# First key and value groups inside the first norm, sub keys turned in the second norm, context pairs read from the banks

**Trace summary.** The page is one execution under the profiler, slowest core; times in us unless marked ns, Lnnn a source line. Parts: engine busy times, 40 slices in busy tenths (PEclk is TensorE's granted clock), DMA queues, the critical chain, the costliest instruction groups (busy, mean ns, idle before and its releaser), DMA issues. The chain is left out here.

```text
span 3738.4 us, 28411 instructions
## 1 busy us (share of the span) xinstructions
PE 3090.4 (83%) x9458; PEld 1504.2 (40%) x9458; DVE 1916.9 (51%) x4302; ACT 801.3 (21%) x2176; POOL 1024.9 (27%) x938
## 2 busy tenths in 40 slices
PE   6989898999987777777777777799989987777776
PEld 4444554444442232232222222444558663232222
DVE  1474333111267667676766765355341257676654
ACT  2354332100211111111111111234231021111111
POOL 0011221000024444444444444110220004444443
PEclk8999999999999999999999999999999999999999
DMA  5113513221249999999999999522524429999997
GB/s 200 36 37 105 194 68 130 73 90 56 71 181 421 421 421 418 417 412 417 412 421 413 408 421 421 226 61 93 212 78 130 144 85 422 422 419 421 418 420 329
DMA packets 226888, 985.57 MB, mean 264 GB/s; under 512 B 18883, under 2 KB 71029, under 8 KB 128437
## 3 DMA queue, kind: packets, MB, share of 16 engines
q0 software_dynamic: 113792, 815.86, 53.0%
q1 hardware_dynamic: 110928, 167.26, 13.3%
q10 hardware_dynamic: 2020, 0.62, 0.1%
HBM read 982.64 MB, written 1.05 MB: 263 GB/s over the span
## 5 line engine op out<-in xcount | busy, mean ns | idle before, releaser
L1058 PE MATMUL banks<-ring,arena 128*128 128x512 f32 x1840 | 871.0, 618 | 286.7 <-ACT arena L1439 286.6
L1058 PE MATMUL banks<-arena 128*128 128x512 f32 x1232 | 585.8, 619 | 215.2 <-ACT arena L1439 215.2
L1928 DVE SCALAR_TENSOR_TENSOR arena<-ring,arena 128x1024 f32<-128x1024 f32 x460 | 559.5, 1225 | 359.8 <-DMA ring<-in_peer_uv,arena 355.9
L557 POOL DMA_INDIRECT ring<-in_peer_uv,arena x460 | 525.1, 1141 | 613.2 <-PE banks L1058 593.8
L557 POOL DMA_INDIRECT arena<-in_peer_uv,arena x308 | 350.3, 1137 | 1209.3 <-POOLq L623 778.6
L1058 PEld LDWEIGHTS banks<-ring,arena 128*128 128x128 f32 x1840 | 340.5, 194 | 815.4 <-ACT arena L1439 463.3
L1439 ACT ACTIVATE arena<-ident,arena 128x128 f32<-128x128 f32 x768 | 266.3, 394 | 1588.3 <-DVE arena L1935 1588.3
L706 PE MATMUL banks<-hT,ring 128*128 128x512 f32 (+1 forms) x1536 | 527.9, 498 | 2.9 <-ACTq L1451 2.9
L1928 DVE SCALAR_TENSOR_TENSOR arena<-arena 128x1024 f32<-128x1024 f32 x308 | 375.4, 1225 | 277.1 <-DMA arena<-in_peer_uv,arena 275.5
L1058 PEld LDWEIGHTS banks<-arena 128*128 128x128 f32 x1232 | 228.8, 195 | 567.7 <-ACT arena L1439 304.5
L706 PEld LDWEIGHTS banks<-hT,ring 128*128 128x128 f32 x1536 | 291.0, 191 | 218.4 <-issue 196.6
(11 more groups left out here) (233 smaller groups left out, 2590.3 us busy)
## 6 DMA issues: line engine op xcount, KB each, us to landing
ring<-in_w_mod SPq DMA_DIRECT2D x24, 2048.0 KB, 12.5
ring<-in_w_in SPq DMA_DIRECT2D x34, 1024.0 KB, 5.4
ring<-in_w_in SPq DMA_DIRECT2D x16, 2048.0 KB, 8.0
ring<-in_w_pq SPq DMA_DIRECT2D x8, 2048.0 KB, 7.9
ring<-in_w_oc SPq DMA_DIRECT2D x8, 1024.0 KB, 7.9
ring<-in_w_out SPq DMA_DIRECT2D x4, 2048.0 KB, 7.7
ring<-in_peer_uv,arena POOLq DMA_INDIRECT x460, 13.6
arena<-in_peer_uv,arena POOLq DMA_INDIRECT x308, 13.6
```

The source lines that it names most:

```text
L557: pool.indirect_dma_start(out=slots[k % R], out_offset=None, in_=table, in_offset=bass.IndirectOffsetOnAxis(ap=e["idx"][:, i, k % PK:k % P ...
L1058: last = nc.tensor.matmul(bank[i % 2 + 2 * c][:, :], e["diag"][:, g % DB, :], slots[k % R][:, D + 512 * c:D + 512 * (c + 1)], start=(k % P ...
L1928: v.scalar_tensor_tensor(out=e["junk"][:, g % 2, :], in0=slots[(g - first) % R][:, 0:D], scalar=1.0, in1=e["tok"][:, i, :], op0=ALU.mult, ...
```

**Old kernel.**

| | before |
|---|---|
| time, median of 3 runs | 3743.22 us (3741.79 to 3745.89) |
| the profiled execution's own time, and its span | 3740.23 us, 3738.4 us |
| TensorE matmul busy | 3090.4 us (83%) |
| VectorE busy | 1916.9 us (51%) |
| ScalarE busy | 801.3 us (21%) |
| GpSimd busy | 1024.9 us (27%) |
| read from HBM | 982.64 MB, 263 GB/s over the span |
| expert matmuls (L1058), 1840 + 1232 | 871.0 + 585.8 us busy |
| gathers of expert rows, 460 + 308 | 13.6 us each from issue to landing |

**Computes.**

```python
def _dense_attention(q, k, v, sink):          # context tokens, layer 0 only
    s = jnp.einsum('bqgrd,bkgd->bgrqk', ...).astype(jnp.float32) * dh ** -0.5
    if sink is not None:                      # branch A has a sink logit for each head, branch B none
        s = jnp.concatenate([s, s_sink], axis=-1)
    p = jax.nn.softmax(s, axis=-1)[..., :L].astype(v.dtype)
    return jnp.einsum('bgrqk,bkgd->bqgrd', p, v).reshape(B, L, H * dh)

def _peer(h, p):                              # blocks of 128 tokens
    q = _rmsnorm((xb @ p['w_pq']).reshape(PEER_BLOCK, PEER_HEADS, 2, PEER_HALF), p['pq_g'])
    s = jnp.einsum('tphd,phnd->tphn', q, p['sub_keys']).astype(jnp.float32)
    ...                                       # top 16 x top 16, top 16 of the sums: idx, g
    act = jax.nn.gelu(jnp.einsum('td,tpkd->tpk', xb, u_tab[idx]), approximate=False)
    return jnp.einsum('tpk,tpkd->td', g * act, v_tab[idx])

def _layer(x, ctx, c_act, cctx_act, p, cos, sin, last):
    h = _modulate(x, p['norm1'], sh1, sc1)
    hc = _modulate(ctx, p['norm1'], csh1, csc1)
    y, yc = _token_mixers(h, hc, p, cos, sin, last)   # proj = h @ w_in, three mixers, merge
    x = x + g1 * y
    h2 = _modulate(x, p['norm2'], sh2, sc2)
    if last:
        return x + g2 * _peer(h2.reshape(B * S, D), p).reshape(B, S, D), ctx
    ...                                       # the context tokens too, in layer 0
```

**Patch.** In norm1 TensorE runs the four key and value groups of attnA (`token_group` with 256 columns) between the turns and after the last one; attnA no longer starts with them. Their evictions stay where they were, at the start of attnA on ScalarE. In norm2 TensorE turns the sub keys ahead of the norm's turns (`sub_key_turns`); the pick no longer starts with it. In attnA and attnB the steps of context tiles (`i >= LT`, layer 0 alone) take the maximum on VectorE from the banks, ScalarE reads the banks for the exponentials, and the scores of the second step after wait for these exponentials. In attnA the sink enters the maximum and the sum by small operations of their own. Blank lines and unchanged context are cut from the diff.

```diff
@@ -405,7 +405,7 @@
                 qT=a(4 * NT * P).rearrange("p (c t) -> p c t", c=4),
                 mask=a(LT * SEQ).rearrange("p (t k) -> p t k", t=LT),
                 PT=a(2 * 2 * 512).rearrange("p (b s k) -> p b s k", b=2, s=2),
-                nmax=a(NT * 8), rsum=a(NT * 8), rinv=a(NT * 8),
+                nmax=a(NT * 8), rsum=a(NT * 8), rinv=a(NT * 8), sink_exp=a(NT * 8), nsink=a(8),
                 ss=a(NT * 16).rearrange("p (t h) -> p t h", t=NT),
             )
             if br == 1:
@@ -652,12 +652,20 @@
                     pe.wait_ge(S["evac_" + engine], count)
                 return group_bank(n, j)
-            def token_group(n, j, i):
+            def sub_key_turns(n):
+                for j in range(4):
+                    b = open_group(n, j)
+                    for c in range(4):
+                        last = nc.tensor.transpose(b[:, P * c:P * (c + 1)], slot_view(n)[:, 4 * j + c, :], ident[:, :])
+                    last.then_inc(S["group_done"], 1)
+            def token_group(n, j, i, w=512):
                 sv = slot_view(n)
                 b = open_group(n, j)
                 for k in range(KC):
-                    m = nc.tensor.matmul(b[:, 0:512], hT[:, k, P * i:P * (i + 1)], sv[:, k, 0:512],
+                    m = nc.tensor.matmul(b[:, 0:w], hT[:, k, P * i:P * (i + 1)], sv[:, k, 0:w],
                                          start=(k == 0), stop=(k == KC - 1))
                 m.then_inc(S["group_done"], 1)
@@ -732,6 +740,9 @@
                 elif kind in ("norm1", "norm2"):
                     a = arena_norm()
                     turns = norm_turns(kind, l)
+                    ahead = RUN_UNITS[r + 1][0]
+                    if kind == "norm2":
+                        sub_key_turns(ahead)
                     for p, (i, back) in enumerate(turns):
                         ready = max(p - 1, turns.index((i, False)) + 1 if back else 0)
                         if not back:
@@ -746,12 +757,20 @@
                                 last = nc.tensor.transpose(bank[4 + 2 * (p % 2) + half][:, P * c:P * (c + 1)],
                                                            src, ident[:, :])
                             last.then_inc(S["norm_T"], 1)
+                        if kind == "norm1" and p >= 2:
+                            token_group(ahead, p - 2, p - 2, 256)
+                    if kind == "norm1":
+                        for i in range(NT - 2, NT):
+                            pe.wait_ge(S["norm_dve"], at("norm_dve", i + 1))
+                            pe.wait_ge(S["norm_act"], at("norm_act", i + 1))
+                            token_group(ahead, i, i, 256)
                 elif kind in ("attnA", "attnB"):
                     br = 0 if kind == "attnA" else 1
                     a = arena_attn(br)
                     kw = 128 if br == 0 else 512
                     kc = kw // P
-                    tokens_major(units[0], 256 if br == 0 else 512, NT)
+                    if br == 1:
+                        tokens_major(units[0], 512, NT)
                     if br == 0:
                         tokens_major(units[1], 512, nq)
                         tokens_major(units[2], 512, NT)
@@ -785,6 +804,8 @@
                         lo = 0 if i < LT else SEQ
                         if m >= 2:
                             pe.wait_ge(S["score_max"], at("score_max", m - 1))
+                            if PAIRS[l][m - 2][0] >= LT:
+                                pe.wait_ge(S["probs"], at("probs", m - 1))
                         for side in range(2):
                             rows = slice(HD * side, HD * (side + 1))
                             last = nc.tensor.matmul(bank[2 + 2 * (m % 2) + side][:, lo:SEQ + CTX],
@@ -993,13 +1014,6 @@
                 elif kind == "pick":
                     a = arena_peer()
                     us, upq = units[0], units[1:]
-                    sv = slot_view(us)
-                    for j in range(4):
-                        b = open_group(us, j)
-                        for c in range(4):
-                            last = nc.tensor.transpose(b[:, P * c:P * (c + 1)], sv[:, 4 * j + c, :], ident[:, :])
-                        last.then_inc(S["group_done"], 1)
-
                     def score(gr):
                         n, j = upq[gr // 4], gr % 4
                         pe.wait_ge(S["evac_act"], GROUPS[UNITS[n]["at"][j]][1])
@@ -1221,6 +1235,17 @@
                         i, c = PAIRS[l][m]
                         lo, hi = 0 if i < LT else SEQ, 513 if br == 0 else 512
                         act.wait_ge(S["score_max"], at("score_max", m + 1))
+                        if i >= LT:
+                            b, n = bank_pair(2 + 2 * (m % 2)), 8 * i + 2 * c
+                            if br == 0:
+                                nc.scalar.activation(a["sink_exp"][:, n:n + 2], a["sink_exp"][:, n:n + 2], ACT.Exp)
+                            for side in range(2):
+                                last = nc.scalar.activation(a["S"][:, m % NS, side, SEQ:512], b[:, side, SEQ:512],
+                                                            ACT.Exp, bias=a["nmax"][:, n + side:n + side + 1],
+                                                            scale=HD ** -0.5,
+                                                            accum_out=a["rsum"][:, n + side:n + side + 1])
+                            last.then_inc(S["probs"], 1)
+                            return
                         for side in range(2):
                             n = 8 * i + 2 * c + side
                             sc = a["S"][:, m % NS, side, lo:hi]
@@ -1708,6 +1733,19 @@
                         n = 8 * i + 2 * c
                         sc, b = a["S"][:, m % NS, :, :], bank_pair(2 + 2 * (m % 2))
                         dve.wait_ge(S["scores"], at("scores", m + 1))
+                        if i >= LT:
+                            link(v.tensor_reduce(a["rinv"][:, n:n + 2], b[:, :, SEQ:512], AX.X, ALU.max))
+                            if br == 0:
+                                pairs = [z.rearrange("p (s c) -> p s c", s=2)[:, :, c] for z in (a["nsink"], sink[:, :])]
+                                link(v.scalar_tensor_tensor(out=a["nmax"][:, n:n + 2], in0=a["rinv"][:, n:n + 2],
+                                                            scalar=-HD ** -0.5, in1=pairs[0],
+                                                            op0=ALU.mult, op1=ALU.min))
+                                last = v.tensor_tensor(a["sink_exp"][:, n:n + 2], a["nmax"][:, n:n + 2], pairs[1], ALU.add)
+                            else:
+                                last = v.tensor_scalar(a["nmax"][:, n:n + 2], a["rinv"][:, n:n + 2], -HD ** -0.5, None,
+                                                       ALU.mult)
+                            last.then_inc(S["score_max"], 1)
+                            return
                         if m >= NS:
                             dve.wait_ge(S["probs_T"], at("probs_T", m - NS + 1))
                         if i < LT:
@@ -1726,12 +1764,17 @@
                         i, c = PAIRS[l][m]
                         lo, n = 0 if i < LT else SEQ, 8 * i + 2 * c
                         dve.wait_ge(S["probs"], at("probs", m + 1))
+                        if br == 0 and i >= LT:
+                            link(v.tensor_tensor(a["rsum"][:, n:n + 2], a["rsum"][:, n:n + 2],
+                                                 a["sink_exp"][:, n:n + 2], ALU.add))
                         link(v.reciprocal(a["rinv"][:, n:n + 2], a["rsum"][:, n:n + 2]))
                         for side in range(2):
                             sc = a["S"][:, m % NS, side, lo:512]
                             last = v.tensor_scalar(sc, sc, a["rinv"][:, n + side:n + side + 1], None, ALU.mult)
                         last.then_inc(S["probs_scaled"], 1)
+                    if br == 0:
+                        link(v.tensor_scalar(a["nsink"], sink[:, :], -1.0, None, ALU.mult))
                     nm = len(PAIRS[l])
                     score_max(0)
                     for m in range(nm):
```

**Outcome.** Run time stayed within half a per cent, down by 0.23%.

The changed kernel takes 3735.61 us (median of 19 runs, 3729.95 to 3743.95), the kernel before 3744.8 us (19 runs). The ratio over all runs is 0.9977 with a 95% interval of 0.9971 to 0.9984, which is 8.6 us less (6.0 to 10.9); the two medians alone differ by 9.2 us. The forecast was 3735 us.

What follows compares the result with a forecast made beforehand. Most of the span is expert retrieval waiting for gathered rows; where the change acts, TensorE sets the pace, with VectorE beside it in attention pairs. 2.7 + 1.2 + 3 + 1.6 = 8.5 us of 3743.2 gives 3735 us, range 3729 to 3742.

Steps and rivals of the forecast that it cites:

- First norm, layer 0: Key and value groups behind the norm's turns: TensorE ends near 67.0 us, next projection at 68.3 against 71.0, 2.7 us saved.
- First norm, layer 1: Same move of the key and value groups in layer 1, where the restart costs less: an estimated 1.2 us saved.
- Second norm: Sub keys' transposes (1.97 us in the pick) turned ahead in idle TensorE time: 1.5 us a layer, 3 us.
- Context pairs: 16 pairs in layer 0 lose a 0.68 us copy; sink operations and waiting scores return most: 0.1 us each, 1.6 us.
- The way to slower: Context pairs' bank loop: 3.2 us a pair instead of 2.11, 16 pairs lose 17 us, time 3752; slower 0.05.
- the bound of 0.2%: Whole kernel: 8.5 us saved of 3743.2 lies close to it; faster 0.50, within 0.2% 0.45, slower 0.05.

**Why the prediction was right, and where its sum was not.**

The main cause of the 8.6 us (ratio 0.9977, 0.9971 to 0.9984) is the first norm: with the four key and value groups put behind its turns and nothing else changed, the kernel took 3738.03 us against 3743.22, 5.2 us less (1.9 to 8.6). In one pair of traces its two stretches are 3.93 of the 6.72 us that all places of the change save.

- **First norm, layer 0.** The forecast set the end of the groups at 67.0 us and the next projection at 68.3, 2.7 us saved. The trace has 67.24 and 67.90, and the stretch is 2.96 us shorter. The size was right in this pair of executions; the wait behind the meeting, taken as 1.3 us, is 0.66. The forecast read the gain as one difference of two times. An experiment split it: the old kernel with 12 transposes that nobody reads in the 2.02 us wait, and nothing moved, saves 1.76 us of that stretch (one execution); the first group then runs at a granted clock of 1.00 and not 0.64. So in this pair more than half of the gain in layer 0 is the clock that TensorE keeps behind the wait; the rest, 1.20 us, is what the shorter waits leave when the clock rises somewhat later among the turns. The Trainium skill, "TensorE: Matmul & The Clock Gate", Part 1, says that "the default state is throttled, and activity releases the throttle"; the trace agrees, with a clock of 0.50 at the start of the norm and 1.00 after its turns.
- **First norm, layer 1.** Forecast 1.2 us, because "the restart costs less" there; measured 0.97 in the same pair. That held for the one trace that was read, not for the code: with the norm unchanged this stretch took 29.96 us, 29.89 and, in a third execution, 31.94, where the clock was 0.64 behind the wait as in layer 0. With the groups moved the two stretches took 28.1 to 29.0 us in all three executions, and the clock did not fall. On the average of three executions each the place saves 3.3 us in layer 0 and 2.2 in layer 1, 5.4 us where the forecast had 3.9.
- **Second norm: the step that failed.** The forecast put the sub keys' transposes "in idle TensorE time", for 1.2 to 2 us a layer and 1.5 in the sum. Measured: 0.45 and 0.61 us; with this part alone the same, and no difference in the whole time (ratio 1.0, 0.999 to 1.0009). There was not enough idle time for them: of the 4.36 us that TensorE idled ahead of the norm's first turn, 2.73 went by before the sub keys could start, which left 1.63 us. At the head of the stage they took 3.29 us in layer 0 (granted clock 0.61), not the 1.97 us of the pick (1.00), and the norm's first turn came 1.46 us later. The clock came up earlier and gave most of that back (the first two turns 2.30 us instead of 3.65), so the norm's last turn came 0.48 us late, while the way from it to the projection became 0.93 us shorter. The sum was to have 3 us from this and got 1.06.
- **Context pairs.** Forecast 1.6 us, measured 0.44 + 1.29 = 1.73, and the same with this part alone. That small sink operations give most of the copy back holds for attnA (0.05 us saved a pair); attnB has no sink, so only one of the small operations, and saves 0.16 us a pair on average, until TensorE sets the pace at 1.81 us. The forecast's 0.1 us a pair is right for neither, only for their mean.
- **The way to slower** was a loop through the two pairs of banks, as the scores now wait for the exponentials, with 3.2 us a pair. It did not come: but for the first pairs, which take up to 2.2 us with the change and 2.4 without, pairs take 1.8 to 2.1 us, against 2.05 to 2.11 before. (The 3752 us given for it still counts the 1.6 us that the pairs were to save; without them the sum is 3753.7.)
- **The total.** The forecast's sum was 8.5 us; the timed saving is 8.6, with an interval of 6.0 to 10.9, which is 0.23% and lies across the bound of 0.2% that the forecast called close. The places add up to 6.72 us in one pair of traces. On the average of all executions in which a place stands in its old or in its new form they give 5.4 us for the first norm, 0.9 for the second and 1.7 for the pairs, 8.1 us in all; with so few executions this is rough. That the forecast hits the timed number to a tenth is therefore partly luck: the term of the second norm was about three times too large, that of the first norm too small.

**What to carry to other kernels.**

Where TensorE waits for the last evictions before a stage's first matmuls, move matmuls whose inputs are ready into that wait: the gain is the wait and the clock that TensorE keeps, and both can be read from the stretch before and behind it. Price work that is moved to the head of a stage by the clock granted there, not by its time at the old place (here 3.29 us, not 1.97). And when executions differ by more than the change is worth, measure the stretch around each place, in several executions where the clock in it is not always the same, and leave the total to repeated timing.

**What was not expected of the hardware.**

Behind a wait of 2.02 us TensorE had a granted clock of 0.64 over 4.8 us, although the clock still read 1.00 during the wait; with 12 transposes in that wait it stayed at 1.00. The same code does not always meet this: in layer 1 the clock was 1.00 behind a wait of 1.67 us in two executions, and 0.64 behind one of 1.98 us in a third, in which the clock had risen later among the turns. And the stretch from the gated linear attention of layer 0 to its merge, the same code in all kernels, took between 314.1 and 321.1 us in seven executions, while the merge to its last product took 322.73 us in all of them; from 440 to 620 us the granted clock was 0.98 in the shortest and 0.92 in the longest.
